# Attention times values with the values stationary, two heads in the array's column halves, in a two-layer decoder kernel

## What was changed

`pv` now holds the values stationary (128x64) and moves the turned probabilities; head number i of the order goes to partitions 0 to 63 or 64 to 127 of the result, so that neighbouring matmuls lie in different column halves of the array. The result has head columns on the partitions, so VectorE copies it to SBUF (`out_copied`) and TensorE turns it back with four transposes (`o_turned`) ahead of `divided`. SB does the same; its squares and its norm then read bank 3. The result lies in bank 5 where it was in bank 7. Around this: the causal masks of the scores are filled in by a function of their own (`masks`), which for bank 5 waits until the result has been copied out; `probs_T` of the third part goes behind `group_T`, and the third copy to ScalarE (`probs_last`) in MOBA and SWA; `group_low`, the splits of units 13 and 14, and those of `proj` and `pT` stand in other places.

```diff
+                def head_out(i, bank):
+                    return ps[(i % 2) * HD:(i % 2 + 1) * HD, bank,
+                              (i // 2) * 256:(i // 2 + 1) * 256]
                 def pv(g, v, bank, order=PAIRED):
...
-                            for h in range(H):
-                                pe.matmul(ps[:, bank, h * HD:(h + 1) * HD],
-                                          pt[:, h * P:(h + 1) * P], v(h, 0), start=True,
-                                          stop=True, skip_group_check=True)
+                            for i, h in enumerate(order):
+                                pe.matmul(head_out(i, bank)[:, 0:P], v(h, 0),
+                                          pt[:, h * P:(h + 1) * P], start=True, stop=True,
+                                          skip_group_check=True)
                             continue
-                        for i, h in enumerate(order[part:part + 2]):
-                            for k in range(TT):
-                                c = PART_COLS[part].start + i * 256 + k * P
-                                mm = pe.matmul(ps[:, bank, 256 + h * HD:256 + (h + 1) * HD],
-                                               pt[:, c:c + P], v(h, k), start=(k == 0),
+                        for k in range(TT):
+                            for i in (part, part + 1):
+                                c = PART_COLS[part].start + (i - part) * 256 + k * P
+                                mm = pe.matmul(head_out(i, bank)[:, P:SEQ], v(order[i], k),
+                                               pt[:, c:c + P], start=(k == 0),
                                                stop=(k == TT - 1), skip_group_check=True)
                     mm.then_inc(F["pv_ready"], 1)
+                def o_turned(n, bank, order=PAIRED):
+                    pe.wait_ge(F["o_copied"], base["o_copied"] + n + 1)
+                    for t in range(TT):
+                        o = ps[:, bank, t * GW:(t + 1) * GW].rearrange(
+                            "p (a b n) -> p a b n", a=2, b=2)
+                        for j in range(2):
+                            mm = pe.transpose(o[:, :, j, :] if order == PAIRED else o[:, j],
+                                              oT[:, j * 256 + t * P:j * 256 + (t + 1) * P],
+                                              ident[:])
+                    mm.then_inc(F["o_T"], 1)
-                def half_scores(g, q, k, prev_mask, order):
+                def masks(g, prev_mask):
...
-                    for bank in (5, 6):
+                    for bank in (6, 5):
+                        if bank == 5:
+                            pe.wait_ge(F["o_copied"], base["o_copied"] + g + 1)
# TensorE's list
                 scores(0, lambda h: mT[0:QK, 0, h, :], lambda h: mT[0:QK, 1, h, :])
+                o_turned(0, 3)
...
-                pe.wait_ge(F["mix_low"], base["mix_low"] + 1)
-                pv(0, lambda h, k: mkv[:, k, h, NOPE:], 7)
+                pv(0, lambda h, k: mkv[:, k, h, NOPE:], 5)
+                masks(1, None)
... (the turns of SWA's queries and keys)
+                pe.wait_ge(F["mix_low"], base["mix_low"] + 1)
+                o_turned(1, 7)
                 half_scores(1, ...)
                 project_out(0, (0, 1))
                 project_out(0, (2,))
+                probs_T(1, (0, 1))
                 group_T(1)
+                probs_T(1, (2,))
                 project_out(0, (3,))
-                probs_T(1)
+                pv(1, lambda h, k: v_moba[:, k, h * HD:(h + 1) * HD], 5)
+                masks(2, above)
                 pe.wait_ge(F["mix_low"], base["mix_low"] + 2)
-                pv(1, lambda h, k: v_moba[:, k, h * HD:(h + 1) * HD], 7)
+                o_turned(2, 7)
                 half_scores(2, ...)
                 project_out(1, (0, 1, 2))
+                probs_T(2, (0, 1))
                 group_T(2)
+                probs_T(2, (2,))
                 project_out(1, (3,))
-                probs_T(2)
+                pv(2, ..., 5, GROUPED)
                 pe.wait_ge(F["mix_low"], base["mix_low"] + 3)
-                pv(2, ..., 7, GROUPED)
-                project_out(2)
+                project_out(2, (0, 1))
+                o_turned(3, 7, GROUPED)
+                project_out(2, (2, 3))
                 project_out(3, (0, 1, 2))
                 group_T(3)
# VectorE's list
+                def out_copied(n, bank):
+                    dve.wait_ge(F["pv_ready"], base["pv_ready"] + n + 1)
+                    dve.tensor_copy(oT, ps[:, bank, :]).then_inc(F["o_copied"], 1)
...
-                dve.tensor_copy(group_cols(hn, 0), ...)
+                out_copied(0, 3)
...
                 probs_out(0)
                 rotated(2, "swa_qk")
-                divided(1, 7, DENS[0], 2)
+                out_copied(1, 5)
+                divided(1, 7, DENS[0])
                 low(11)
                 row_max(1, RS_MOBA)
                 group_norm(1)
                 low(12)
                 probs_out(1)
+                out_copied(2, 5)
+                divided(2, 7, DENS[1])
+                row_max(2, RS_SWA, GROUPED, S_SINK)
+                group_norm(2)
... (the split of proj, which stood ahead of divided(2))
                 probs_out(2)
+                low(13)
+                out_copied(3, 5)
+                low_half(14, 0)
+                divided(3, 7, DENS[2])
+                low_half(14, 1)
                 group_norm(3)
```

More of the change, by code:

```diff
@@ L136 @@
     "scores_ready": 9, "upper_rows": 3, "softmax_bias": 9, "sink_arg": 3,
-    "sink_exp": 1, "probs_ready": 24, "probs_T": 9, "pt_ready": 9, "pv_ready": 4,
-    "out_low": 1, "group_out": 4, "group_sq": 8, "group_done": 4, "sb_z": 3, "sb_abs": 3, "sb_exp": 3,
+    "sink_exp": 1, "probs_ready": 24, "probs_T": 9, "pt_ready": 7, "pv_ready": 4, "o_copied": 4, "o_T": 4, "pt_last": 2,
+    "out_low": 1, "group_out": 3, "group_sq": 8, "group_done": 4, "sb_z": 3, "sb_abs": 3, "sb_exp": 3,
     "sb_log": 3, "sb_soft": 3, "sp_high": 3, "sp_low": 3, "sb_minus": 3, "sb_probs": 3, "groups_T": 4, "mix_ready": 4, "mix_low": 4,
@@ L273, in build @@
         sb_e, sb_sp = pb, pt
+        oT = lat[:, 0:512]
         cT_h, cT_l = (a[:, 0:768].rearrange("p (k n) -> p k n", k=3) for a in (pb_r, pt_r))
@@ L636, in exps, with probs_last @@
                                            ).then_inc(F["probs_ready"], 1)
+                def probs_last(g):
+                    act.wait_ge(F["pv_ready"], base["pv_ready"] + g + 1)
+                    copied(pt[:, PART_COLS[2]], ps[:, PART_BANKS[2], :], "probs_T",
+                           PARTS * (g + 1), "pt_last")
                 def group_squares(n):
                     c = GROUP_ORDER[n] * GW
-                    act.wait_ge(F["group_out"], base["group_out"] + n + 1)
+                    if n:
+                        act.wait_ge(F["group_out"], base["group_out"] + n)
+                    else:
+                        act.wait_ge(F["o_T"], base["o_T"] + 1)
                     for t in range(TT):
-                        act.activation(junk(t), hn[:, t, c:c + GW], ACT.Square,
+                        src = hn[:, t, c:c + GW] if n else ps[:, 3, t * GW:(t + 1) * GW]
+                        act.activation(junk(t), src, ACT.Square,
                                        accum_out=stat(ST_G + 4 * n + t)
@@ L813, in _ @@
                 group_mix(1)
+                probs_last(1)
                 act.wait_ge(F["p_landed"], base["p_landed"] + 16)
@@ L826, in _ @@
                 group_mix(2)
+                probs_last(2)
                 high(14)
@@ L1051, in half_scores @@
                                       skip_group_check=True)
+                def half_scores(g, q, k, order):
                     def tile_0(i):
@@ L1072, in half_scores, with probs_T @@
                     tile_0(1).then_inc(F["scores_ready"], 2)
-                def probs_T(g):
-                    for part, used in enumerate((2, 6, 8)):
+                def probs_T(g, parts=range(PARTS)):
+                    for part in parts:
+                        used = (2, 6, 8)[part]
                         pe.wait_ge(F["probs_ready"], base["probs_ready"] + 8 * g + used)
@@ L1082, in probs_T @@
                         mm.then_inc(F["probs_T"], 1)
+                def head_out(i, bank):
+                    return ps[(i % 2) * HD:(i % 2 + 1) * HD, bank,
+                              (i // 2) * 256:(i // 2 + 1) * 256]
                 def pv(g, v, bank, order=PAIRED):
                     for part in range(PARTS):
-                        pe.wait_ge(F["pt_ready"], base["pt_ready"] + PARTS * g + part + 1)
+                        if g and part == 2:
+                            pe.wait_ge(F["pt_last"], base["pt_last"] + g)
+                        else:
+                            pe.wait_ge(F["pt_ready"],
+                                       base["pt_ready"] + (2 * g + 1 if g else 0) + part + 1)
@@ L1271, in _ @@
                 pe.wait_ge(F["sb_probs"], base["sb_probs"] + 3)
```

(61 more changed lines are left out.)

## The program it belongs to

```python
for i in range(DEPTH):
    proj = rms_norm(x, attn_norm[i]) @ w_in[i]
    o_a = stick_breaking_attn(...)          # group SB
    o_b = causal_softmax_attn(q_m, k_m, v_m)  # MLA
    o_c = sliding_window_sink_attn(...)     # SWA
    o_d = moba_attn(q_d, k_d, v_d)          # MOBA
    groups = rms_norm(stack([o_a, o_b, o_c, o_d]), group_norm[i])   # each group by itself
    x = x + groups.reshape(B, S, MIX_WIDTH) @ w_o[i]
    u = causal_depthwise_conv(rms_norm(x, ffn_norm[i]) @ w_up[i], conv_w[i], conv_b[i])
    x = x + (silu(u[..., :D_FF]) * u[..., D_FF:]) @ w_down[i]
    x = x + (p[i] @ ple_proj[i]) * sigmoid(x @ ple_gate[i])
```

## Where the time went without the edit

| what | value |
|---|---|
| median of 3 runs | 669.44 us (669.35 to 670.4) |
| the profiled execution | 669.66 us, its span 667.9 us |
| TensorE matmul busy | 658.0 us, 99% |
| VectorE busy | 435.6 us, 65% |
| ScalarE busy | 422.0 us, 63% |
| GpSimd busy | 404.8 us, 61% |
| granted TensorE clock | 0.999 of full speed |
| chain that ended last | PE 89%, DVE 7%, ACT 2% |

### Profiler output for the unedited kernel

How to read it: one execution, slowest core, us unless ns; L and a number is a source line. 1 busy time by engine, 2 the same in 40 slices (tenths; PEclk the granted TensorE clock), 3 DMA queues, 4 the chain that set the end, 5 groups by cost and what they waited for, 6 DMA issues and landing times.

```text
span 667.9 us, 9533 instructions
## 1 busy us (share of the span) xinstructions
PE 658.0 (99%) x3784; PEld 571.6 (86%) x3784; DVE 435.6 (65%) x619; ACT 422.0 (63%) x629; POOL 404.8 (61%) x216
## 2 busy tenths in 40 slices
PE   7999999999999999999999999999999999999997
PEld 5988988888888888888889889888888888888885
DVE  6977787749898985003488588865689898910033
ACT  6669875776767675334474897747776767643342
POOL 5523500288888887987841163005888888889871
PEclk9999999999999999999999999999999999999999
DMA  9962233675555555553386421155555555555411
GB/s 321 374 227 64 68 123 110 199 247 191 191 190 190 191 190 188 189 189 106 107 297 228 158 95 64 64 190 182 192 189 190 190 189 193 190 190 188 158 31 64
DMA packets 74445, 115.18 MB, mean 172 GB/s; under 512 B 2336, under 2 KB 58272, under 8 KB 74144
## 3 DMA queue, kind: packets, MB, share of 16 engines
q1 hardware_dynamic: 73248, 111.75, 50.2%
q10 hardware_dynamic: 1152, 2.81, 1.2%
HBM read 113.51 MB, written 1.05 MB: 172 GB/s over the span
## 4 chain that ended last, share of the span: by engine, by line
PE 89%; DVE 7%; ACT 2%; DMA 1%; issue 1%; SPq 0%; ACTq 0%
PE ps L1441 24%; PE ps L940 14%; PE ps L942 14%; PE ps L941 14%; PE ps L1443 12%; ACT pb L632 1%; PE ps L1097 1%; PE ps L992 1%; DMA raw<-w_in 1%; DVE st L1685 1%; PE ps L1080 1%; PE ps L954 1%; DVE wl L1901 1%; PE ps L1027 1%; DVE hn L1990 1%
## 5 line engine op out<-in xcount | busy, mean ns | idle before, releaser
L459 POOL TENSOR_TENSOR wl<-raw,wh 128x2048 fp32r<-128x2048 f32 (+1 forms) x74 | 334.3, 4521 | 85.2 <-ACT wh L578 85.2
L1441 PE MATMUL ps<-hT_hl,wh 128*128 128x512 f32 x688 | 238.6, 392 | 0.0
L578 ACT ACTIVATE wh<-raw 128x2048 fp32r<-128x2048 f32 (+1 forms) x102 | 186.2, 1828 | 75.4 <-PE ps L942 68.5
L1443 PE MATMUL ps<-hT_hl,wl 128*128 128x256 f32 x688 | 193.3, 281 | 0.0
L1441 PEld LDWEIGHTS ps<-hT_hl,wh 128*128 128x128 f32 x688 | 129.2, 188 | 28.2
L1443 PEld LDWEIGHTS ps<-hT_hl,wl 128*128 128x128 f32 x688 | 129.4, 188 | 0.0
L446 POOL TENSOR_SCALAR st<-st 128x2 f32<-128x2 f32 (+3 forms) x26 | 11.1, 426 | 124.7 <-ACT lat L643 67.8
L940 PE MATMUL ps<-wh,hT_hl 128*128 128x512 f32 (+1 forms) x220 | 80.9, 368 | 0.0
L942 PE MATMUL ps<-wh,hT_hl 128*128 128x512 f32 (+1 forms) x220 | 79.0, 359 | 0.0
L941 PE MATMUL ps<-wl,hT_hl 128*128 128x512 f32 (+1 forms) x220 | 78.9, 359 | 0.0
L1925 DVE TENSOR_TENSOR x<-x,ps 128x512 f32<-128x512 f32 x16 | 10.8, 684 | 99.5 <-PE ps L942 97.5
(11 more groups left out here) (306 smaller groups left out, 1173.3 us busy)
## 6 DMA issues: line engine op xcount, KB each, us to landing
raw<-w_up SPq DMA_DIRECT2D x44, 1024.0 KB, 5.1
raw<-w_down SPq DMA_DIRECT2D x22, 1024.0 KB, 4.9
raw<-w_in SPq DMA_DIRECT2D x16, 1024.0 KB, 9.2
raw<-w_o SPq DMA_DIRECT2D x6, 1024.0 KB, 4.9
raw<-ple_gate SPq DMA_DIRECT2D x6, 1024.0 KB, 4.8
raw<-w_in SPq DMA_DIRECT2D x4, 704.0 KB, 5.3
ng<-norm_gains ACTq DMA_DIRECT2D x2, 1024.0 KB, 6.6
raw<-w_o SPq DMA_DIRECT2D x4, 512.0 KB, 4.0
```

The costliest lines, as they stand in the source:

```text
L459: pool.tensor_tensor(wl[:, slot, 0:n], raw[:, slot, 0:n], w_high(u)[:, 0:n].bitcast(F32), ALU.subtract).then_inc(done, 1)
L578: act.activation(w_high(u)[:, c:n], raw[:, slot, c:n], ACT.Copy).then_inc(h_made, 1)
L1441: pe.matmul(both, high[:, c], hU_all[:, k].rearrange("p a n -> p (a n)"), start=k == 0, stop=False, skip_group_check=True)
L1443: mm = pe.matmul(o, wl[:, slot, c], hU_h[:, k, :], start=False, stop=k == KT - 1, skip_group_check=True)
```

## Forecast, written ahead of the run

TensorE, 99% busy, was taken as the bound. Eight products gaining 0.65 us each give 5.3 us at most, nearly all lost to new waits; each layer ends 0.2 us later, 0.4 in all: 669.8 us, range 667.0 to 672.3.

## Measured

New time over old: 1.0024, so close to no change.

The changed kernel takes 671.19 us (median of 9 runs, 670.86 to 673.55), the kernel before 669.53 us (9 runs). The ratio is 1.0024, 95% interval 1.0016 to 1.0033: 1.66 us slower. That lies in the predicted range. At 0.24% it is just outside the band of 0.2% that was given the largest chance, and the interval (0.16% to 0.33%) reaches across the edge of that band.

The account below looks back on a forecast made before the run.

Parts of the forecast that it names:

- the band of 0.2%: Whole kernel: time within 0.2% of the kernel before, chance 0.42; faster by more 0.28, slower by more 0.30.
- Each product: Product with the values on TensorE: from 2.63 to about 1.5 us, removing 1.1 us, if column halves overlap.
- The turn: Four transposes on TensorE that come back for each product: 0.45 us, leaving net 0.65 us gained per product.
- SB's squares waiting for the turn: SB: the GpSimd work behind the squares releases VectorE late, so it copies probabilities no sooner than 80.3 us.
- stand nearly 2 us before bank 5: MLA: TensorE through its product at 82.7, waiting nearly 2 us for VectorE's copy of the result at about 84.
- the output projection to start near 87.4 us: After the MLA product: the output projection starts near 87.4 us, at 87.12 before.
- MOBA's exponentials: MOBA: VectorE a little over 1 us late into the maxima; TensorE waits near 1 us more, plus 0.4 for bank 5.
- the norm of SWA: End of layer: norm near 114.4 us for 113.91, behind copy, turn and half a split; each layer 0.2 us later.
- The strongest way to the other side: Whole kernel: VectorE and GpSimd keep up, half of the 5.3 us stays, and it takes 666.8 us.

## Afterwards

### Why the prediction was right in the mechanism and short in the size

The main cause of the measured 1.66 us: the result of each product now goes to its norm through two more hops, a copy on VectorE and a turn on TensorE, and what they cost is more than the faster products give. With both hops left out and all else as changed (its results then lie unturned), the kernel took 665.35 us, 4.3 us under the kernel before; with them it is 1.66 us over it, so the hops cost 5.9 us. The new order of work with the old products and no hops took 670.39 us: the order costs 0.75 us, and the faster products give 5.0 us in it. These three make up the 1.66 us. Of the 5.9 us the copy alone makes 1.2 us and the transposes as mere work 1.9 us (666.29 us with the copy only, 667.03 us with transposes that nobody waits for, against the 665.35 us). The remaining 2.8 us appears only when engines wait for the turn, and holds whatever copy and transposes cost together, which no run took apart. The trace shows such waits: VectorE stands 1.44 us between its copy of the MLA result and the division, and MOBA's maxima start 2.8 us later, counted from SB's product, than in the kernel without the hops.

Times "on the old clock" are those of the changed kernel's trace less 0.47 us, by which that profile is late before it reaches anything changed.

- Each product was forecast to fall from 2.63 to about 1.5 us if column halves overlap. Right: 1.47 us in MOBA and 1.46 us in SWA, 1.45 us in SB (69.28 less 67.83); in MLA 1.76 us, as it waited for VectorE's copies. The Trainium skill (TensorEngine Tiling (Array Packing), Performance Considerations) names this change for a moving operand of 64 columns or fewer, a swap of the operands with twofold column tiling; the trace agrees that it makes the product faster, with 24 records in 1.47 us for 24 in 2.63 us.
- The turn was forecast at 0.45 us. Right: 0.45 us (72.85 to 73.30 after SB's).
- SB's squares waiting for the turn were to keep GpSimd and VectorE late, so that the copies of probabilities come no sooner than at 80.3 us. Right: 80.5 us on the old clock. With SB's product alone put back the kernel took 670.38 us, no slower than the changed one although TensorE had 0.64 us a layer more to do.
- TensorE was to stand nearly 2 us before bank 5 and the output projection to start near 87.4 us. The wait was too long in the forecast: it was 1.27 us (83.84 to 85.11, of which the trace names 1.10 as idle), since TensorE reached bank 5 later. The MLA product took 1.76 us, held up by the copies of probabilities, and the masks of two other banks, which the forecast left out, stand ahead of bank 5 and take 0.34 us. What ends the wait is VectorE's copy, which started at 83.9 us on the old clock for the forecast 84, so the start of the projection was right all the same, 87.46 us.
- MOBA's exponentials were to cost TensorE near 1 us and bank 5 another 0.4 us. Right: 0.80 and 0.16 us, and 0.4 us.
- The step that failed is the last: the norm of SWA was to come at 114.4 us and each layer to end 0.2 us later. The norm came at 115.0 us and each layer ended 0.8 us later, 1.6 us in all for the 0.4 forecast. The forecast counted only the copy, the turn and half a split just ahead of that norm, and left out SWA's scores: they now stand behind the bank 5 wait and the turn of MOBA's result. TensorE ends MOBA's product at 97.47 us on the old clock, as before (97.44), then waits 0.4 us for bank 5 and turns for 0.54 us, and is through SWA's scores at 100.61 us for 99.71. So VectorE waited 0.37 us for them and started the maxima at 100.3 us (99.44 before). From the maxima to the norm it is 14.6 us for 14.5 before: the lateness was brought along, not made there. From there to the division VectorE's list (maxima, norm, a split of 2.2 us, copies, splits) has no gap in which to catch up, and TensorE stood 0.8 us before `group_T` of the last group. That is read from the traces; no run took SWA's scores out of that place.
- The strongest way to the other side, VectorE and GpSimd keeping up and 666.8 us, did not come about: only kernels in which no engine waits for a turn came under 669 us (665.35 us with neither hop, 666.29 us with the copy only, 667.03 us with idle transposes).
- That masks, transposes, copies and splits were moved is not the main cause. The 0.75 us of that order (0.2 to 1.5 us by its interval) is a part of the 1.66 us, but the new products with their hops in the old order take 676.85 us, 7.2 us over the kernel before. So with the hops in place the rearrangement saves some 5.5 us.

### What to carry to other kernels

Swapping the operands of a product transposes its result: count the copy and the turn as latency in the list of whoever reads it next, and not only as busy time. When the engine that turns is never idle and the engine that divides is in the chain behind it, a product that is 1.2 us faster can be worth less than nothing. So before such a swap, look for a consumer that can take the result as it lies, and measure the gain with the hops left out: here products that gave 5.0 us did not pay for hops that cost 5.9 us.

### What the runs showed of the hardware

- Two matmuls in different column halves overlap as well as two in row halves: 24 records of 128 columns in 1.47 us, where 16 records with the same number of columns in row halves took 1.51 us (85.61 to 87.12 before). Without overlap two fp32 records of 128 columns took 0.28 us in MLA's scores (69.90 to 70.18 before), from which I estimate 3.3 us for 24. The records of the weights' load of this product fell from 192 ns at 128 columns to 137 ns at 64. The Trainium skill (TensorE: Matmul & The Clock Gate, LDWEIGHTS (loading the stationary operand)) has the load go by columns at 1.2 per ns, by which I estimate 53 ns for 64 columns; the trace agrees in the difference of 55 ns between these two, though not in the length of the records, and the loads for transposes, at 128 columns, stand at 140 ns.
- Going into the products costs about 0.08 us: the last projection's record starts at 67.52 and SB's first at 67.83, where the same step took 0.23 us in the kernel before (67.05 to 67.28). The Trainium skill (TensorEngine Tiling (Array Packing), Key Properties) says that a change of tiling mode drains TensorE; the 0.08 us fit that, but no run here shows a drain apart from whatever else the step costs.
- GpSimd's power (the root of a norm) for twelve numbers a row takes 2.27 us (75.77 to 78.04 after) and one for two numbers 0.70 us. The small one stands ahead of the large one in GpSimd's list, so VectorE gets the whole of its lateness: it came 0.8 us late (74.70 for 73.42 before, less 0.47), and so did VectorE's scaled keys.
